# A transformer block with 32 experts: gate and up matrices laid out with one 8 KB run for each partition

**Trace summary.** The page is one execution under the profiler, slowest core; times in us unless marked ns, Lnnn a source line. Parts: engine busy times, 40 slices in busy tenths (PEclk is TensorE's granted clock), DMA queues, the critical chain, the costliest instruction groups (busy, mean ns, idle before and its releaser), DMA issues. The chain is left out here.

```text
span 1996.9 us, 26921 instructions
## 1 busy us (share of the span) xinstructions
PE 1804.3 (90%) x8987; PEld 1482.5 (74%) x8988; DVE 1181.1 (59%) x2015; ACT 854.9 (43%) x1520; POOL 855.0 (43%) x887
## 2 busy tenths in 40 slices
PE   2999999997999999999995999965999999999970
PEld 2777878764777777777784788854999988888960
DVE  4687889956766766666645555553444444444434
ACT  3535454326777677667684132311222222222214
POOL 0132314103888888888892111122243434434330
PEclk9999999996999999999996999977999999999995
DMA  7656555530000000000006344415899998999948
GB/s 282 197 164 185 172 163 165 147 95 0 6 9 6 9 9 6 11 7 6 11 11 218 105 157 141 143 43 189 278 268 276 279 276 270 278 276 274 272 91 336
DMA packets 216176, 291.05 MB, mean 146 GB/s; under 512 B 24373, under 2 KB 172048, under 8 KB 215834
## 3 DMA queue, kind: packets, MB, share of 16 engines
q1 hardware_dynamic: 193498, 220.60, 33.3%
q0 software_dynamic: 20224, 69.22, 13.9%
q10 hardware_dynamic: 2368, 0.17, 0.1%
HBM read 229.13 MB, written 60.82 MB: 145 GB/s over the span
## 5 line engine op out<-in xcount | busy, mean ns | idle before, releaser
L1212 POOL TENSOR_TENSOR plo<-KR,phi 128x512 fp32r<-128x512 f32 (+1 forms) x320 | 352.3, 1118 | 44.8 <-ACT KR L1171 44.6
L1020 DVE TENSOR_REDUCE cmax<-tbank 128x1 f32<-128x512 f32 (+2 forms) x320 | 193.4, 605 | 106.4 <-PE tbank L835 101.2
L1170 ACT ACTIVATE phi<-tbank 128x512 fp32r<-128x512 f32 (+1 forms) x320 | 170.7, 533 | 141.6 <-PE tbank L884 137.1
L387 PE MATMUL pbank<-hhi,wslhi 128*128 128x512 f32 x512 | 207.9, 406 | 6.7 <-DVE wsllo L440 6.7
L1946 DVE TENSOR_SCALAR xTe<-ebank,modcol 128x256 f32<-128x256 f32 (+1 forms) x128 | 53.7, 472 | 258.9 <-PE ebank L1864 137.6
L387 PE MATMUL pbank<-hhi,wsllo 128*128 128x512 f32 x512 | 201.9, 394 | 0.0
L387 PE MATMUL pbank<-hlo,wslhi 128*128 128x512 f32 x512 | 201.9, 394 | 0.0
L331 POOL DMA_DIRECT2D wmod<-in_w_ada x64 | 48.4, 757 | 305.2 <-DVE macc L519 295.2
L1886 PE MATMUL ebank<-xTe,wg 128*128 128x192 f32 x1024 | 171.8, 326 | 3.1 <-DVE ahi L1974 1.8
L1886 PEld LDWEIGHTS ebank<-xTe,wg 128*128 128x128 f32 x1024 | 167.9, 190 | 7.9 <-DVE ahi L1974 2.1
L1886 PE MATMUL ebank<-xTe,wu 128*128 128x192 f32 x1024 | 171.6, 326 | 0.0
(11 more groups left out here) (283 smaller groups left out, 3976.8 us busy)
## 6 DMA issues: line engine op xcount, KB each, us to landing
wg<-in_w_exp_gate SPq DMA_DIRECT2D x32, 1024.0 KB, 5.9
wu<-in_w_exp_up SPq DMA_DIRECT2D x32, 1024.0 KB, 9.0
wd<-in_w_exp_down SPq DMA_DIRECT2D x32, 1024.0 KB, 7.6
wraw<-in_w_in SPq DMA_DIRECT2D x60, 512.0 KB, 4.2
wmod<-in_w_ada POOLq DMA_DIRECT2D x64, 256.0 KB, 3.4
xt<-in_x SPq DMA_DIRECT2D x4, 2048.0 KB, 12.7
wada<-in_w_ada SPq DMA_DIRECT2D x4, 2048.0 KB, 18.7
mixed<-mix_dram SPq DMA_DIRECT2D x16, 512.0 KB, 4.3
```

What stands on the lines that cost most here:

```text
L387: ins = pe.matmul(out, w[:, S % 3, k], h[:, n % 2, k], start=k == 0 and j == 0, stop=k == KD - 1 and j == 2)
L1020: W(ve.tensor_reduce(cmax[:, i % 2, n:n + 1], plain[:, chunk % 2, 0:w], AX.X, ALU.max), plain_read)
L1170: A(act.activation(step_of(phi, m), scores[:, m % 2, j * P:512], ACT.Exp), phi_done)
L1212: po.tensor_tensor(step_of(plo, m), step_of(probs, m), step_of(phi, m).bitcast(F32), ALU.subtract).then_inc(plo_done, 1)
```

**Timings so far.**

| quantity | value |
|---|---|
| time, median of 3 runs (lowest to highest) | 1999.79 us (1994.63 to 2001.11) |
| profiled execution, its span | 1996.9 us |
| PE busy | 1804.3 us, 90% |
| DVE busy | 1181.1 us, 59% |
| ACT busy | 854.9 us, 43% |
| POOL busy | 855.0 us, 43% |
| DMA packets, moved | 216176, 291.05 MB |
| packets under 2 KB | 172048 |
| gate, up and down loads, median from issue to landing | 5.9, 9.0 and 7.6 us |

**Reference program.**

```python
x = x + g1[:, None, :] * (mixed @ w_out[l])
h2 = modulate(rms_norm(x, norm2_g[l]), sh2, sc2)      # h * (1 + scale) + shift, D_MODEL = 1024
x = x + g2[:, None, :] * hier_moe(h2, ...)
...
def hier_moe(h, w_rg, b_rg, w_re, b_re, w_gate, w_up, w_down):
    g_logits = (hf @ w_rg + b_rg).astype(jnp.float32)     # 4 groups, the best one is taken
    e_logits = (hf @ w_re + b_re).astype(jnp.float32).reshape(T, N_GROUPS, EXPERTS_PER_GROUP)
    top_v, top_i = lax.top_k(e_sel, TOP_K)                # 2 of the group's 8 experts
    ...
        a = jax.nn.silu(xb @ w_gate[e]) * (xb @ w_up[e])  # 1024 x 256 each
        return a @ w_down[e]                              # 256 x 1024
```

**Modification.** Feature p\*8+k goes to partition p as its block k, in place of feature k\*128+p. A partition's part of a gate or up matrix is then 8 consecutive rows of 256 floats, one run of 8 KB in DRAM, in place of eight runs of 1 KB. All that is multiplied with these matrices takes the same order: the normed rows are written permuted (so VectorE reads them with a stride of eight elements), the router's weights are loaded in that order, TensorE sums the modulation columns from weights read with a stride of eight, and the bias and norm gain for these columns are loaded anew in that order by two small transfers on ScalarE's queue. The down matrices stay as they were.

```diff
+        bcol, ncol = sb("bcol", [P, 2, KD]), sb("ncol", [P, KD])
...
             def modulation_columns():
                 pe.wait_ge(ld_macc[1], 16)
-                for k in range(2 * KD):
-                    ins = pe.matmul(turn[:, 0, k:k + 1], macc[:, 2 + k // 4, k % 4 * P:(k % 4 + 1) * P],
-                                    cst[:, C_ONE:C_ONE + 1], start=True, stop=True)
+                for half in range(2):
+                    piece = macc[:, 2 + 2 * half:4 + 2 * half].rearrange("p a (m k) -> p k (a m)", k=KD)
+                    for k in range(KD):
+                        at = half * KD + k
+                        ins = pe.matmul(turn[:, 0, at:at + 1], piece[:, k], cst[:, C_ONE:C_ONE + 1], start=True, stop=True)
                 ins.then_inc(mod_summed, 1)
...
-                ve.tensor_scalar(xs[:, b], x2[:, b], xstat[:, b, 2:3], None, ALU.mult).then_inc(xs_ready, 1)
+                ve.tensor_scalar(xs[:, b].rearrange("t (k p) -> t k p", k=KD), x2[:, b].rearrange("t (p k) -> t k p", k=KD),
+                                 xstat[:, b, 2:3], None, ALU.mult).then_inc(xs_ready, 1)
...
             def router_scale():
                 ve.wait_ge(mod_summed, 2)
-                ve.tensor_tensor(modc[:, 16:32], turn[:, 0, 0:16], cols[:, 24:40], ALU.add).then_inc(mod_read, 1)
+                ve.wait_ge(ld_r, 16 * 6)
+                ve.tensor_tensor(modc[:, 16:32], turn[:, 0, 0:16], bcol[:].rearrange("p a k -> p (a k)"), ALU.add
+                                 ).then_inc(mod_read, 1)
                 ve.wait_ge(mod_read, 2)
-                ve.scalar_tensor_tensor(modc[:, 24:32], modc[:, 24:32], 1.0, cols[:, R_N2:R_N2 + 8], ALU.add, ALU.mult
+                ve.scalar_tensor_tensor(modc[:, 24:32], modc[:, 24:32], 1.0, ncol[:], ALU.add, ALU.mult
                                         ).then_inc(mod_read, 1)
...
-            act.dma_start(wr[:, :, NGRP:], T["w_router_expert"].rearrange("l (k p) n -> p (l k) n", p=P)
+            act.dma_start(wr[:, :, NGRP:], T["w_router_expert"].rearrange("l (p k) n -> p (l k) n", k=KD)
                           ).then_inc(ld_r, 16)
+            act.dma_start(bcol[:], T["b_ada"][0, 3 * D:5 * D].rearrange("(a p k) -> p a k", a=2, k=KD)).then_inc(ld_r, 16)
+            act.dma_start(ncol[:], T["norm2_g"].rearrange("l (p k) -> p (l k)", k=KD)).then_inc(ld_r, 16)
...
-            wgd = T["w_exp_gate"].rearrange("l e (k p) n -> p (l e k) n", p=P)
-            wud = T["w_exp_up"].rearrange("l e (k p) n -> p (l e k) n", p=P)
+            wgd = T["w_exp_gate"].rearrange("l e (p k) n -> p (l e) (k n)", k=KD)
+            wud = T["w_exp_up"].rearrange("l e (p k) n -> p (l e) (k n)", k=KD)
...
-                        sp.dma_start(wg[:, b], wgd[:, bass.ds(ep * 2 * KD + b * KD, KD), :]).then_inc(ld_gu[b], 16)
-                        sp.dma_start(wu[:, b], wud[:, bass.ds(ep * 2 * KD + b * KD, KD), :]).then_inc(ld_gu[b], 16)
+                        sp.dma_start(wg[:, b:b + 1].rearrange("p a k n -> p a (k n)"), wgd[:, bass.ds(ep * 2 + b, 1), :]).then_inc(ld_gu[b], 16)
+                        sp.dma_start(wu[:, b:b + 1].rearrange("p a k n -> p a (k n)"), wud[:, bass.ds(ep * 2 + b, 1), :]).then_inc(ld_gu[b], 16)
```

More of the change, by code:

```diff
@@ L1494, in router_scale @@
                 ve.wait_ge(mod_summed, 2)
-                ve.tensor_tensor(modc[:, 16:32], turn[:, 0, 0:16], cols[:, 24:40], ALU.add).then_inc(mod_read, 1)
+                ve.wait_ge(ld_r, 16 * 6)
+                ve.tensor_tensor(modc[:, 16:32], turn[:, 0, 0:16], bcol[:].rearrange("p a k -> p (a k)"), ALU.add
+                                 ).then_inc(mod_read, 1)
                 ve.wait_ge(mod_read, 2)
-                ve.scalar_tensor_tensor(modc[:, 24:32], modc[:, 24:32], 1.0, cols[:, R_N2:R_N2 + 8], ALU.add, ALU.mult
+                ve.scalar_tensor_tensor(modc[:, 24:32], modc[:, 24:32], 1.0, ncol[:], ALU.add, ALU.mult
                                         ).then_inc(mod_read, 1)
                 ve.wait_ge(mod_read, 3)
-                ve.wait_ge(ld_r, 16 * 4)
                 for k in range(KD):
@@ L1521, in _ @@
         def _(act):
-            act.dma_start(wr[:, :, 0:NGRP], T["w_router_group"].rearrange("l (k p) n -> p (l k) n", p=P)
+            act.dma_start(wr[:, :, 0:NGRP], T["w_router_group"].rearrange("l (p k) n -> p (l k) n", k=KD)
                           ).then_inc(ld_r, 16)
-            act.dma_start(wr[:, :, NGRP:], T["w_router_expert"].rearrange("l (k p) n -> p (l k) n", p=P)
+            act.dma_start(wr[:, :, NGRP:], T["w_router_expert"].rearrange("l (p k) n -> p (l k) n", k=KD)
                           ).then_inc(ld_r, 16)
+            act.dma_start(bcol[:], T["b_ada"][0, 3 * D:5 * D].rearrange("(a p k) -> p a k", a=2, k=KD)).then_inc(ld_r, 16)
+            act.dma_start(ncol[:], T["norm2_g"].rearrange("l (p k) -> p (l k)", k=KD)).then_inc(ld_r, 16)
             act.dma_start(rbias[:, 0:NGRP], T["b_router_group"][0, :].partition_broadcast(P)).then_inc(ld_r, 16)
```

**Effect.** About level: a run takes 0.5% more time than it did.

The changed kernel takes 2009.07 us (2008.21 to 2009.36, four runs) against 1999.63 us before (four runs): ratio 1.005, interval [1.0035, 1.0065], about 10 us slower. Further down, one run of 7798.94 us and one of 4027.54 us lie far above all others of their kernels (the slow state) and are left out of the medians. The profiled executions are 2007.4 and 1996.9 us long.

A forecast was written before the change was run, and what follows sets the result against it. TensorE was taken to bound both the expert and projection stages. 1999.8 + 0 (experts) + 1 (small loads) + 0.5 + 0.5 (first and last scaling) gave about 2001 us, 8 times in 10 between 1994 and 2008.

The forecast's parts named there:

- Experts: Expert stage: TensorE bounds it, loads have some 24 us to land in 5.9 and 9.0, so 8 KB runs bring about 0 us.
- the landing might halve: Gate and up loads in the expert stage: 8 KB runs may halve the landing of 5.9 and 9.0 us.
- The faster way that was named: Unseen transfer slowdowns, or first experts' gathers queued behind weight loads: freed DMA time gives 10 us, 1990 us; faster 0.12.
- The strided scaling: Normed rows in the projection: 0.754 us becomes 1.1 to 1.5; first and last of sixteen cost perhaps 0.5 us each.
- fourteen of the sixteen lie under a TensorE that is always busy: Output projection: fourteen of sixteen longer scalings are hidden behind TensorE's work, so only the first and last cost time.
- The small loads: Two more loads on ScalarE's queue before the first projection: about 1 us, partly hidden under the output weights' wait.
- The modulation columns: TensorE's 6.66 us in the projection stage, now loading weights with a stride: no change, up to 1 us.
- The slower way that was named: Strided weight loads on TensorE take double the time: 2007 us; chance of a slower kernel 0.18.

**Why the prediction was wrong.**

Main cause: the change made one VectorE instruction 0.45 us longer in a loop whose chain runs through it, which cost 5.7 us over 13 tiles, and it changed the order of a small weight load so that ScalarE's queue stood still at the start of a stage, which cost 4.6 us; the matrices' layout itself gives back 1 to 2 us in the traces, ahead of the first expert. With only the strided scaling put into the kernel before, it took 2008.24 in place of 2000.08 us, and its 13 tiles 5.9 us more. With only the router weights' old order put back into the changed kernel, it took 2005.74 in place of 2009.07 us, and the first projection matmul came 5.2 us sooner after the stage's start. The whole times do not match these pieces exactly: in both profiled executions the first expert's gate matmuls ran at a lower granted clock and took 2.9 and 2.0 us longer. The sizes are therefore read from the traces.

- **Experts: right.** The forecast was that TensorE bounds them, that a load has some 24 us for a landing of under 10, and that longer runs are worth about 0 us. From the first to the last expert's gate matmul it is 530.25 us before and 530.26 after, with the DMA engines at a lower share (0.93 and 0.90 in the same 100 us). That the landing might halve was wrong: the medians went from 5.9 and 9.0 us to 6.8 and 9.3. Over all eight profiled kernels they are 5.8 to 6.5 and 8.9 to 9.8 us with 1 KB runs, 5.9 to 7.2 and 8.5 to 10.7 with 8 KB runs, so in this stage the number of pieces did not set the landing. The faster way that was named, gathers for the first expert that queue behind the weight loads, is there in small: its wait went from 9.30 to 8.29 us, not by 10.
- **The strided scaling: size right, place wrong.** It was taken at 1.1 to 1.5 us, a factor for which no row stood, and measured 1.20. The step that failed is "fourteen of the sixteen lie under a TensorE that is always busy". The row that showed TensorE busy for 180.00 us of 180 counts matmuls whose ends are modelled; the weight loads in the same loop waited 0.33 us in each tile for ScalarE's copy. The loop was bound by a chain VectorE, ScalarE, TensorE, and took 14.186 us; with the longer scaling it took 14.624, 5.7 us over 13 periods. With the next tile's mean and reciprocal moved ahead of the same strided instruction, a tile took 14.047 us and the weight load waited for nobody: only then does TensorE set the loop. The Trainium skill, page "Perfetto Trace Analysis", section "Identifying the Most-Contended Engine", says that the matmuls' busy share is no good measure of how near the limit TensorE is and points to the weight loads' share. The trace agrees that the full matmul row misled, 180.00 of 180 us. The weight loads took 152.20 of the same 180 us, a share of 0.85, and 0.86 in the loop that TensorE set, so here it was their wait, more than their share, that told the two apart.
- **The small loads: right cost, wrong suspect.** The two added loads were put at 1 us, partly hidden. Alone they cost nothing measurable (ratio 1.0003, interval 0.9992 to 1.0013). The term that was missing, at nothing without a reason, is the new order of the router weights, 144 KB in all: their larger load landed after 17.0 in place of 8.5 us, and the load behind them on ScalarE's queue was held, for 3.7 us (5.0 us when that was a bias of 2 KB). ScalarE's first operation and TensorE's first matmul came 4.6 us later, counted from the stage's start. With the old order back, all loads issue in 0.5 to 0.8 us each and the 4.6 us are gone.
- **The modulation columns: near, by luck.** Forecast at no change, at most 1 us, they went from 6.66 to 7.74 us. The stride does cost: at a granted clock of 1.00 a weight load took 335 ns with the stride and 192 without, 1.7 times as long. Before the change most of these loads happened to run at a granted clock of 0.50, where they took 333 ns without a stride (rows in the last section), so little was left to lose. The slower way that was named, strided weight loads at double the time, is thus half true, and it cost 1.1 us here and not the 6 us between 2001 and its 2007.
- **The sum.** 0.5 us before the stage, 4.6 for the queue, 1.5 in the first two tiles (1.1 of them the modulation columns), 5.7 in the loop, less 1.7 ahead of the first expert and 0.1 at the end, make the 10.5 us between the two profiled executions. The forecast's terms, 1 + 0.5 + 0.5 us on 1999.8, make 2001.8, stated as 2001.

What stays open: why the router weights drain more slowly in the new order. It is neither the number of packets nor their length: ScalarE's queue moved 2784 packets in the changed kernel and as many when these weights were back in their old order, and the 1024 pieces of 128 bytes of the larger load took 13 ns each at the median in both. But at most 5 of them were under way at a time in the changed kernel, against 17 in the old order, and in the first 8 us of the stage the queue moved 1180 packets against 2114. No run here tells what keeps them apart.

**What to carry to other kernels.**

A stage with a full matmul row can still be bound by a chain of other engines: look at what ended the weight loads' waits, and follow an instruction on an "idle" engine to what stands behind it in that engine's order, not only to who reads its result. When a layout is changed for a large load, price each small thing that must follow it, the small loads' order above all, and look at what the issuing engine has to do next. Here the cheap repairs are in the order of work. Two operations moved ahead of the long one won back 7.5 us in the loop, more than the 5.7 that it had lost. The other repair, loads that nobody needs yet away from the queue of an engine that starts the stage, is shown by half: with the two small loads on GpSimd's queue 2.5 of the 4.6 us came back, and the router weights themselves were not moved in any run, nor were both repairs tried together.

**What the runs showed of the hardware.**

A VectorE multiply of 128 x 1024 float32 by a column took 0.754 us with contiguous operands and 1.20 us when it read with a stride of 32 bytes; with the stride on both sides it took 1.226 us. The Trainium skill, page "SBUF — State Buffer", section "Door 1: The DMA port swizzle", says that accesses which stay in one 16-byte line run at full rate and each step to another line costs; the trace agrees in direction, 1.20 us against 0.754.

A weight load of 128 x 128 float32 took 192 ns with contiguous rows and 335 ns when it read with a stride of 32 bytes, both at a granted clock of 1.00; at a granted clock of 0.50 it was 333 and 335 ns. Windows of 2 us within the modulation columns: without the stride at full clock (the kernel before with the strided scaling alone), without it at half clock (the kernel before), with it at full clock (the changed kernel). The number in the second pair of brackets counts weight loads, the third number from the end is the granted clock:

```profile
1091.81:1093.81 2.00, 2.00 (x20) 2.00 (x20) 1.89 (x2) 0.00 (x0) 0.00 (x0) 1.00 0.01 2
```

```profile
1090.45:1092.45 2.00, 2.00 (x11) 2.00 (x11) 1.94 (x2) 0.00 (x0) 0.00 (x0) 0.50 0.33 106
```

```profile
1092.91:1094.91 2.00, 2.00 (x11) 2.00 (x10) 1.87 (x3) 0.00 (x0) 0.00 (x0) 1.00 0.31 80
```

TensorE's clock at the first gate matmuls differed between profiled executions with the same kind of work ahead of them. Windows of the changed kernel and then of the kernel before with the strided scaling alone, from the first gate matmul (columns as above):

```profile
1394.33:1399.33 5.00, 5.00 (x31) 5.00 (x32) 0.00 (x0) 0.00 (x0) 1.88 (x2) 1.00 0.61 169
```

```profile
1392.23:1397.23 5.00, 5.00 (x16) 5.00 (x17) 0.00 (x0) 0.00 (x0) 1.89 (x2) 0.50 0.59 194
```

After a wait of 8 to 9 us for the first gather and 16 transposes, one ran at 2.4 GHz and one at 1.2 GHz, and the 32 matmuls took 5.46 and 8.38 us. Over the eight profiled executions they took 5.46 us in four and 7.34 to 8.45 us in the others. That is up to 3 us, about a third of what was to be settled here, and no edit changes these matmuls. Each kernel was profiled once, so it is not shown whether the clock goes with the kernel or with the execution; executions of one kernel do differ, as the mean granted clock of the kernel before ranged from 0.946 to 0.956 over 29 timed runs.
